# A scan of 16 chunks: half of a block inversion moved from VectorE to GpSimd, and its group norm spread over more chunks

## The chip, the cores and the metric

The kernel runs on one core of one Trainium2 chip. The metric is the device time of one execution in microseconds. Before the change three runs took 2829.87, 2831.05 and 2831.39 us, a median of 2831.05.

## What is computed

The reference is one inference step of a two-layer decoder trunk. In each layer the input is normed and projected; then an RWKV-7 time mixing over 8 heads of 64 and a windowed attention run side by side, their outputs are projected and added to the residual, and a gated feed-forward network follows. It is done for a prompt of 1024 tokens and for 8 single-token samples that share the weights. What matters here is the time mixing of the prompt, a recurrence over the tokens, followed by a norm within each head:

```python
def rwkv7_scan(r, decay, k, v, a_, b_, S0):
    def step(S, inp):
        r_t, w_t, k_t, v_t, a_t, b_t = inp
        sa = jnp.einsum('bhij,bhj->bhi', S, a_t)
        S = S * w_t[:, :, None, :] + sa[..., None] * b_t[:, :, None, :] + v_t[..., None] * k_t[:, :, None, :]
        y = jnp.einsum('bhij,bhj->bhi', S, r_t)
        return S, y
...
    mean = jnp.mean(y, axis=-1, keepdims=True)
    var = jnp.mean(jnp.square(y - mean), axis=-1, keepdims=True)
    yn = ((y - mean) * lax.rsqrt(var + LNX_EPS)).reshape(Bn, T, A_WIDTH)
    yn = yn * W['lnx_g'][l].astype(F32) + W['lnx_b'][l].astype(F32)
    bonus = (jnp.sum(rh * kh * W['r_k'][l].astype(F32), axis=-1, keepdims=True) * vh).reshape(Bn, T, A_WIDTH)
    out = (yn + bonus) * g.astype(F32)
```

## The kernel before

The kernel is written by hand for each engine: every engine has its own program, and named semaphore steps tie them together (`wait_ge(vector_steps, e.at("gone1_30"))` waits until VectorE has finished the step of that name). An engine runs its instructions strictly in the order in which they are written, so an instruction that waits holds everything behind it on that engine.

The recurrence runs in 16 chunks of 64 tokens, all heads at once. Within a chunk the tokens depend on each other through a triangular system of 64 unknowns for each head. The kernel inverts these systems ahead of the scan, in two halves: f = 0 serves chunks 0 to 7 and f = 1 chunks 8 to 15. For each half VectorE transposes the systems so that 128 pairs of 32x32 blocks lie side by side (`blocks_in`, L1286), inverts the blocks by elimination (`eliminate`, L1289 to L1298: 31 rounds of one product and one sum, each of (31-j)(j+1) elements, each waiting for the one before), and transposes the result back in three steps (`blocks_out` twice, L1302, and `corner_out`, L1307). TensorE then completes each 64x64 inverse chunk by chunk, one ahead: `corner_in` (L1994) needs `blocks_out(f, 1)`, `corner_back` (L2004) needs `corner_out(f)`. GpSimd zeroes one corner of the result (L560) when `blocks_out(f, 0)` is done.

In chunk n TensorE does, in order: the product with the state (L2051, which waits for `S_new` of chunk n-1), the Gram products of chunk n+1 (L1943), `corner_in` of n+1 (L1994), the solve (L2067), transposes of keys and, every second chunk, of values for later chunks (L1954, L1963), the new state (L2078), the output y (L2083, L2086), and two steps for chunk n+1 (L1976, L2004). ScalarE copies intermediate results from PSUM to SBUF, the output of each chunk into a token tile among them (L899). VectorE masks the Gram matrices (L1324) and updates the state in two instructions (`S_add` L1411, `S_new` L1413).

Every two chunks, 128 tokens are complete (m = 0 to 7). Their group norm goes through VectorE (mean L1333, centre L1335), ScalarE (squares L851), VectorE (variance L1342), ScalarE (root L856), VectorE (reciprocal L1348, scale L1355, gain L1357, bonus L1359), TensorE (transposes back, `tokens_back`, L2033) and VectorE (gate, L1366). Three tables at L320 say in which chunk n the parts for which m are issued:

```python
CENTRE_AT = {7: 0, 8: 1, 9: 2, 10: 3, 11: 4, 12: 5, 14: 6}
SQUARE_AT = {8: 0, 9: 1, 10: 2, 11: 3, 12: 4, 13: 5, 15: 6}
NORM_AT = {9: 0, 10: 1, 11: 2, 12: 3, 13: 4, 14: 5}
```

So no norm runs before chunk 7, and a norm is in progress in every chunk from 9 to 14. Five token tiles and five bonus tiles (L302, L303) hold what waits; some of them, the gain, the squares and the normed tiles lie where the elimination has worked, so they are free only after it. VectorE's order in a chunk (L1382 to L1417) is written out: the elimination's rounds for f = 1 are dealt over chunks 1 to 5 in the portions of the table at L1378, before and after the Gram masks; then the norm's parts; then the state update; then the bonus and the gate. After the last chunk VectorE norms m = 6 and 7 and goes on with the samples (L1541 to L1551); ScalarE waits for the gate of m = 5 (L905) and casts the first weights of the output projection (L608), and GpSimd subtracts to get their low parts (L509).

SyncE issues the loads; L449 to L452 load the norm's gain when the second elimination is done, and the sample states after it.

## Time and profile before

| | |
|---|---|
| profiled execution, its own time | 2831.24 us |
| its span | 2829.4 us |
| median of three runs | 2831.05 us |
| TensorE busy | 2711.2 us, 96% |
| VectorE busy | 1528.6 us, 54% |
| ScalarE busy | 851.5 us, 30% |
| GpSimd busy | 592.6 us, 21% |
| mean granted TensorE clock | 0.968 |

A row of a timeline gives the start in us from the span's start, the duration in us, the engine, the line of the kernel, the operation, what it writes and reads, the count of instructions merged, and in brackets how long the engine sat idle before it and which engine, tile and line released it. PE is TensorE, DVE is VectorE, ACT is ScalarE, POOL is GpSimd. In the view of stages each row has the stretch, its length, then busy time (and instructions) of PE, PE's weight load, DVE, ACT and POOL, the granted clock as a share of 2.4 GHz, and the DMA's share and rate. Layer 0's scan lies at about 424 to 546 us, layer 1's at about 1820 to 1942 us; both have the same order of instructions.

### The profile page before, as it was taken

To read this page: it belongs to the slowest core of one execution; us is meant where nothing else is said; L and a number is where in the kernel's file an instruction comes from. 1 tells how busy PE (TensorE), PEld (TensorE's weight loads), DVE (VectorE), ACT (ScalarE), POOL (GpSimd) and SP (SyncE) were. 2 spreads that over 40 slices of the span, in tenths; PEclk is the share of its full clock that TensorE was granted. 3 is DMA by queue.
4 is the path that set the end of the run, shared out by engine and by line. 5 is a ranking of instruction groups with operands and counts; after the bars stand their busy time and mean duration, and the time that the engine had idled before them with its cause. 6 is when DMAs were issued, how large, how long until landed. Compare 5 with 4: busy or idle time off the path is not lost.

```text
span 2829.4 us, 49249 instructions
## 1 busy us (share of the span) xinstructions
PE 2711.2 (96%) x20740; PEld 2570.8 (91%) x20740; DVE 1528.6 (54%) x2769; ACT 851.5 (30%) x1809; POOL 592.6 (21%) x293
## 2 busy tenths in 40 slices
PE   7999979799999999999999998888999999999998
PEld 7989757699999999999998896777999999999998
DVE  7684698856333333333477847888553333333334
ACT  4362355424111111111324624453321111111112
POOL 2111300223222222222221132003322222222223
PEclk9999969899999999999999998798999999999999
DMA  5102200322111111111231021014211111111111
GB/s 165 38 23 71 95 9 22 122 70 82 45 46 52 45 46 45 45 45 46 78 108 31 27 85 70 9 32 133 78 60 46 45 46 46 48 52 51 46 45 61
DMA packets 57738, 163.18 MB, mean 58 GB/s; under 512 B 9520, under 2 KB 24368, under 8 KB 56752
## 3 DMA queue, kind: packets, MB, share of 16 engines
q1 hardware_dynamic: 54064, 151.59, 16.8%
q0 software_dynamic: 3456, 8.45, 1.0%
q8 instruction: 165, 2.70, 0.4%
q14 instruction: 53, 0.43, 0.1%
HBM read 137.20 MB, written 21.77 MB: 56 GB/s over the span
## 4 chain that ended last, share of the span: by engine, by line
PE 77%; DVE 14%; ACT 5%; issue 3%; DMA 0%; SPq 0%; POOL 0%; DVEq 0%; ACTq 0%
PE bank L1686 22%; PE bank L1688 22%; PE bank L1687 22%; ACT a_scores L672 2%; PE bank L1943 1%; DVE a_stats L1137 1%; DVE a_scores L1134 1%; DVE a_stats L1139 1%; PE bank L2013 1%; DVE act_low L1023 1%; DVE proj L1216 1%; DVE n_square_sum L1058 1%; PE bank L2051 1%; PE bank L1708 1%; PE bank L2024 1%
## 5 line engine op out<-in xcount | busy, mean ns | idle before, releaser
L1686 PE MATMUL bank<-act_high,w_high 128*128 128x344 f32 x3504 | 1142.0, 326 | 20.6 <-DVE act_low L1023 13.4
L1688 PE MATMUL bank<-act_high,w_low 128*128 128x344 f32 x3504 | 1121.8, 320 | 0.0
L1687 PE MATMUL bank<-act_low,w_high 128*128 128x344 f32 x3504 | 1120.7, 320 | 0.0
L509 POOL TENSOR_TENSOR w_low<-w_raw,w_high 128x1024 fp32r<-128x1024 f32 x200 | 493.0, 2471 | 1753.9 <-ACT w_high L608 1745.8
L1686 PEld LDWEIGHTS bank<-act_high,w_high 128*128 128x128 f32 x3504 | 661.7, 189 | 40.7 <-POOL w_low L509 14.9
L1687 PEld LDWEIGHTS bank<-act_low,w_high 128*128 128x128 f32 x3504 | 660.1, 188 | 5.0 <-issue 2.4
L1688 PEld LDWEIGHTS bank<-act_high,w_low 128*128 128x128 f32 x3504 | 661.2, 189 | 0.0
L1634 DVE TENSOR_TENSOR resid<-bank,resid 128x344 f32<-128x344 f32 x528 | 270.6, 516 | 210.1 <-PE bank L1688 210.1
L608 ACT CAST w_high<-w_raw 128x1024 fp32r<-128x1024 f32 x200 | 206.4, 1043 | 527.0 <-PE bank L1688 527.0
L1686 PE MATMUL bank<-f_mid_high,w_high 128*128 128x344 f32 x1056 | 341.1, 323 | 4.0 <-DVE resid L1634 4.0
L1688 PE MATMUL bank<-f_mid_high,w_low 128*128 128x344 f32 x1056 | 339.7, 322 | 0.0
L1687 PE MATMUL bank<-f_mid_low,w_high 128*128 128x344 f32 x1056 | 336.9, 319 | 0.0
L1519 DVE TENSOR_TENSOR f_silu<-bank,s_rstd 128x344 f32<-128x344 f32 x132 | 68.1, 516 | 383.5 <-PE bank L1688 383.5
L1534 DVE TENSOR_TENSOR f_mid<-f_silu,bank 128x344 f32<-128x344 f32 x132 | 67.8, 514 | 343.6 <-PE bank L1688 343.1
L1686 PEld LDWEIGHTS bank<-f_mid_high,w_high 128*128 128x128 f32 x1056 | 198.6, 188 | 10.1 <-DVE resid L1634 9.7
L1688 PEld LDWEIGHTS bank<-f_mid_high,w_low 128*128 128x128 f32 x1056 | 198.5, 188 | 0.0
L1687 PEld LDWEIGHTS bank<-f_mid_low,w_high 128*128 128x128 f32 x1056 | 198.5, 188 | 0.0
L953 ACT CAST f_mid_high<-f_mid 128x344 fp32r<-128x344 f32 x132 | 63.4, 480 | 390.6 <-DVE f_mid L1534 390.6
L946 ACT ACTIVATE f_silu<-f_silu 128x344 f32<-128x344 f32 x132 | 64.9, 492 | 377.6 <-DVE f_silu L1519 377.5
L1216 DVE TENSOR_TENSOR proj<-bank,s_rstd 128x344 f32<-128x344 f32 x126 | 63.4, 510 | 158.8 <-PE bank L1688 157.9
L672 ACT ACTIVATE a_scores<-a_scores,a_stats 128x256 f32<-128x256 f32 (+1 forms) x128 | 61.8, 484 | 70.1 <-DVE a_stats L1142 70.1
L1539 DVE TENSOR_TENSOR f_mid_low<-f_mid,f_mid_high 128x344 fp32r<-128x344 f32 x132 | 67.7, 513 | 8.3 <-ACT f_mid_high L953 3.3
(274 smaller groups left out, 2755.5 us busy)
## 6 DMA issues: line engine op xcount, KB each, us to landing
w_raw<-wts SPq DMA_DIRECT2D x200, 512.0 KB, 3.6
resid<-x SPq DMA_DIRECT2D x3, 1376.0 KB, 9.5
att_high_keep<-a_high_tmp SPq DMA_DIRECT2D x8, 516.0 KB, 2.8
att_keep<-proj SPq DMA_DIRECT2D x8, 516.0 KB, 2.6
act_high<-att_high_keep POOLq DMA_DIRECT2D x2, 2064.0 KB, 9.2
act_low<-att_keep POOLq DMA_DIRECT2D x6, 688.0 KB, 4.8
x_keep<-resid SPq DMA_DIRECT2D x3, 1376.0 KB, 6.3
o_y<-resid SPq DMA_DIRECT2D x2, 1376.0 KB, 5.7
```

The source lines that it names most:

```text
L509: eng.tensor_tensor(wl[s][:, :], raw[s][:, :], wh[s][:, :].bitcast(F32), ALU.subtract).then_inc(w_low, 1)
L608: eng.copy(wh[s][:, :], raw[s][:, :]).then_inc(w_high, 1)
L672: a(v, v, ACT.Exp, bias=st(i, 1, j), accum_out=st(i, 3, j)).then_inc(scalar_steps, e.step())
L946: a(sil[:, c, :], sil[:, c, :], ACT.Silu).then_inc(scalar_steps, e.step(f"ff{i}_sil{j}{c}"))
L1216: tt(proj[:, k, cs(c)], bank[win_bank(u, c)][:, 0:CW], rstd[:, c, :], ALU.mult).then_inc(vector_steps, e.step(f"win_ev{u}{c}"))
L1519: tt(sil[:, c, :], bank[c][:, 0:CW], rstd[:, c, :], ALU.mult).then_inc(vector_steps, e.step(f"ff{i}_root{j}{c}"))
L1534: tt(midf[:, c, :], sil[:, c, :], bank[3 + c][:, 0:CW], ALU.mult).then_inc(vector_steps, e.step(f"ff{i}_mid{j}{c}"))
L1539: tt(ml[:, j, cs(c)], midf[:, c, :], mh[:, j, cs(c)].bitcast(F32), ALU.subtract).then_inc(vector_steps, e.step(f"ff{i}_low{j}{c}"))
L1634: tt(x[:, k, cs(c)], bank[(DOWN_LAST if i == NR - 1 else DOWN)[n % (4 if i == NR - 1 else 2)]][:, 0:CW], x[:, k, cs(c)], ALU.add).then_inc ...
L1686: mm(out, wh[s][:, wcols], act_h, start=start, stop=False)
L1687: mm(out, wh[s][:, wcols], act_l, start=False, stop=False)
L1688: return mm(out, wl[s][:, wcols], act_h, start=False, stop=stop)
```

## The change

The elimination of the half f = 1 leaves VectorE and is issued on GpSimd, all 31 rounds in one run, from the end of the input transpose in chunk 0. VectorE waits for it at the top of chunk 7 and does the three transposes of that half there. The half f = 0 stays as it was.

The norm is cut into more pieces (mean, centre, variance, scale, gain with bonus, gate), each with a table of its own, from chunk 2 on: m = 0 is normed by chunk 4, m = 1 by chunk 7, m = 2 to 5 by chunks 9, 11, 13 and 15. Token and bonus tiles are three instead of five and lie outside the elimination's area; gain, squares and normed tiles exist twice, one set in the area of f = 0 for m below 3, one in the area of f = 1 for the rest, so the gain is loaded twice. ScalarE takes the squares earlier in the chunk, and its token copies wait for the scale step of the tile's last user instead of the bonus step. After the last chunk the order is scale and gain for m = 6, mean and centre for m = 7, the gate for m = 6, and so on.

```diff
--- before.py
+++ after.py
@@ -299,11 +299,13 @@
         k_rows, b_rows = (lo, hi), (hi, lo)
 
         heads_of = lambda v: v.rearrange("p (g i) -> p g i", g=8)
-        yt = [at(f"y_tokens{m}", 512, (PJ + 12 * T + 512 * m, RING + 4608, RING + 6144)[max(m - 2, 0)]) for m in range(5)]
-        bv = [at(f"y_bonus_v{m}", 512, (PJ + 12 * T + 1536 + 512 * m, RING + 5120, RING + 5632)[max(m - 2, 0)]) for m in range(5)]
-        lgr = at("y_ln_gain", 512, RING + 7168)
-        ysq = at("y_squares", 512, RING + 7680)
-        yn = [at(f"y_normed{q}", 512, RING + 8192 + 512 * q) for q in range(2)]
+        yt = [at(f"y_tokens{m}", 512, PJ + 12 * T + 512 * m) for m in range(3)]
+        bv = [at(f"y_bonus_v{m}", 512, PJ + 12 * T + 1536 + 512 * m) for m in range(3)]
+        lgr = [at(f"y_ln_gain{w}", 512, RING + 4608 + 2560 * w) for w in range(2)]
+        ysq = [at(f"y_squares{w}", 512, RING + 5120 + 2560 * w) for w in range(2)]
+        yn = [[at(f"y_normed{w}{q}", 512, RING + 5632 + 2560 * w + 512 * q) for q in range(2)] for w in range(2)]
+        LATE = 3
+        set_of = lambda m: int(m >= LATE)
         ctok = at("y_bonus", 64, EX + 4320)[:, :].rearrange("p (m g) -> p m g", m=8)
         ymu, yss = at("y_mean", 8, EX + 4384), at("y_root", 8, EX + 4392)
...
@@ -317,9 +319,12 @@
         by4 = lambda v: v[:, 0:32].rearrange("p (k t) -> p k t", k=4)
 
 
-        CENTRE_AT = {7: 0, 8: 1, 9: 2, 10: 3, 11: 4, 12: 5, 14: 6}
-        SQUARE_AT = {8: 0, 9: 1, 10: 2, 11: 3, 12: 4, 13: 5, 15: 6}
-        NORM_AT = {9: 0, 10: 1, 11: 2, 12: 3, 13: 4, 14: 5}
+        MEAN_AT = {2: 0, 4: 1, 6: 2, 8: 3, 10: 4, 12: 5, 14: 6}
+        CENTRE_AT = {2: 0, 5: 1, 8: 2, 9: 3, 11: 4, 13: 5, 15: 6}
+        SQUARE_AT = {3: 0, 5: 1, 8: 2, 9: 3, 11: 4, 13: 5, 15: 6}
+        SCALE_AT = {4: 0, 6: 1, 9: 2, 10: 3, 12: 4, 14: 5}
+        GAIN_AT = {4: 0, 6: 1, 9: 2, 11: 3, 13: 4, 15: 5}
+        NORM_AT = {4: 0, 7: 1, 9: 2, 11: 3, 13: 4, 15: 5}
...
                 eng.wait_ge(vector_steps, e.at("k_up3"))
                 eng.dma_start(wg, row("wg").rearrange("p (w n) -> p w n", w=2)).then_inc(wg_in, e.load("wg_in", "wg_in"))
 
-                eng.wait_ge(vector_steps, e.at("gone1_30"))
-                eng.dma_start(lgr[:, :], row("lgr")).then_inc(lg_in, e.load("lg_in", "lg_in"))
+                eng.wait_ge(vector_steps, e.at("gone0_30"))
+                eng.dma_start(lgr[0][:, :], row("lgr")).then_inc(lg_in, e.load("lg_in", "lg_in"))
+                eng.wait_ge(pool_steps, e.at("gone1_30"))
+                eng.dma_start(lgr[1][:, :], row("lgr")).then_inc(lg_late_in, e.load("lg_late_in", "lg_late_in"))
                 eng.wait_ge(tensor_steps, e.at("z7"))
                 eng.dma_start(SD, row("states").rearrange("p (k b i) -> p k b i", k=4, b=8)).then_inc(state_in, e.load("state_in", "state_in"))
...
@@ -553,11 +560,24 @@
                 eng.wait_ge(shift_out, e.at("shift_out"))
                 eng.wait_ge(scalar_steps, e.at("exp_down0"))
                 eng.tensor_copy(pend, lw[:, :, :, 64]).then_inc(pool_steps, e.step("p_end"))
-                for f in range(2):
+                def corner_zero(f):
+
                     for h in range(2):
                         eng.wait_ge(vector_steps, e.at(f"T_out{f}0"))
                         eng.wait_ge(pool_steps, e.mine())
                         eng.memset(Tt[64 * h + 32:64 * h + 64, f, :, :, 0:32], 0.0).then_inc(pool_steps, e.step(f"T12_zero{f}{h}"))
+
+                corner_zero(0)
+                N, W = elim[1], inv[1][:, :].rearrange("p (t s) -> p t s", t=32)
+                eng.wait_ge(vector_steps, e.at("N_in1"))
+                for j in range(31):
+                    left, done = 31 - j, j + 1
+                    pr = prod[1][:, 0:left * done].rearrange("p (t s) -> p t s", t=left)
+                    eng.wait_ge(pool_steps, e.mine())
+                    eng.tensor_tensor(pr, bcast(N[:, 32 * j + j + 1:32 * j + 32], 2, done), bcast(W[:, j, 0:done], 1, left), ALU.mult).then_inc(pool_steps, e.step())
+                    eng.wait_ge(pool_steps, e.mine())
+                    eng.tensor_tensor(W[:, j + 1:32, 0:done], W[:, j + 1:32, 0:done], pr, ALU.add).then_inc(pool_steps, e.step(f"gone1_{j}"))
+                corner_zero(1)
 
                 def out_low(c, o):
 
...
@@ -873,6 +893,8 @@
                         corner(0, 1, 1)
                     if n % 2 == 0:
                         values(n + 1)
+                    if n in SQUARE_AT:
+                        y_square(SQUARE_AT[n])
                     if n + 1 < NCH:
                         corner(n + 1, 0, 0)
                         corner(n + 1, 1, 0)
@@ -885,16 +907,14 @@
                         keys(n + 1)
                     if n in SQUARE_AT:
                         y_root(SQUARE_AT[n])
-                    if n in CENTRE_AT:
-                        y_square(CENTRE_AT[n])
                     if n - 1 in (12, 13):
                         eng.wait_ge(vector_steps, e.at("y_gated2"))
                         out_high(0, 2 * n - 26)
                         out_high(0, 2 * n - 25)
                     eng.wait_ge(tensor_steps, e.at(f"y{n}"))
-                    if n in (10, 12, 14):
-                        eng.wait_ge(vector_steps, e.at(f"y_n{n // 2 - 5}"))
-                    of_head = yt[n // 2 % 5][HEAD[n % 2], :].rearrange("p (k h i) -> p h k i", k=4, h=2)
+                    if n in (6, 8, 10, 12, 14):
+                        eng.wait_ge(vector_steps, e.at(f"y_scaled{n // 2 - 3}"))
+                    of_head = yt[n // 2 % 3][HEAD[n % 2], :].rearrange("p (k h i) -> p h k i", k=4, h=2)
                     for h in range(2):
                         eng.copy(of_head[:, h], bank[5][HEAD[(n + h) % 2], 0:256].rearrange("p (k i) -> p k i", k=4)
                                  ).then_inc(scalar_steps, e.step(f"y_ev{n}" if h else None))
...
+
                     eng.wait_ge(scalar_steps, e.at(f"y_rt{m}"))
                     eng.reciprocal(yss[:, :], yss[:, :]).then_inc(vector_steps, e.step(f"y_rs{m}"))
                     if m == 0:
-                        eng.wait_ge(lg_in, e.at("lg_in"))
-                        eng.wait_ge(vector_steps, e.at("T_out10"))
+                        eng.wait_ge(vector_steps, e.at("T11_out0"))
+                    if m == LATE:
+                        eng.wait_ge(vector_steps, e.at("T11_out1"))
                     if m > 1:
                         eng.wait_ge(tensor_steps, e.at(f"yt{m - 2}"))
                     eng.wait_ge(vector_steps, e.at(f"y_rs{m}"))
-                    tt(heads_of(z[:, :]), heads_of(yt[m % 5][:, :]), bcast(yss[:, :], 2, HD), ALU.mult).then_inc(vector_steps, e.step(f"y_scaled{m}"))
+                    tt(heads_of(normed(m)[:, :]), heads_of(yt[m % 3][:, :]), bcast(yss[:, :], 2, HD), ALU.mult).then_inc(vector_steps, e.step(f"y_scaled{m}"))
+
+                def y_gain(m):
+
+                    z = normed(m)
+                    if m == 0:
+                        eng.wait_ge(lg_in, e.at("lg_in"))
+                    if m == LATE:
+                        eng.wait_ge(lg_late_in, e.at("lg_late_in"))
                     eng.wait_ge(vector_steps, e.at(f"y_scaled{m}"))
-                    tt(z[:, :], z[:, :], lgr[:, :], ALU.mult).then_inc(vector_steps, e.step(f"y_gain{m}"))
+                    tt(z[:, :], z[:, :], lgr[set_of(m)][:, :], ALU.mult).then_inc(vector_steps, e.step(f"y_gain{m}"))
                     eng.wait_ge(vector_steps, e.at(f"y_gain{m}"))
-                    tt(z[:, :], z[:, :], bv[m % 5][:, :], ALU.add).then_inc(vector_steps, e.step(f"y_n{m}"))
+                    tt(z[:, :], z[:, :], bv[m % 3][:, :], ALU.add).then_inc(vector_steps, e.step(f"y_n{m}"))
 
                 def y_gate(m):
 
...
@@ -1384,25 +1416,26 @@
                         grams(1)
                         bonus_v(0)
                         blocks_in(1)
-                    elif n < 6:
-                        eliminate(1, FIRST[2 * n - 2], FIRST[2 * n - 1])
-                    elif n == 6:
-                        corner_out(1)
+                    elif n == 7:
+                        eng.wait_ge(pool_steps, e.at("gone1_30"))
+                        blocks_out(1, 1)
+                    if n in CENTRE_AT and n not in MEAN_AT:
+                        y_centre(CENTRE_AT[n])
+                    if n in SCALE_AT:
+                        y_scale(SCALE_AT[n])
+                    if n in GAIN_AT:
+                        y_gain(GAIN_AT[n])
                     if 0 < n < NCH - 1:
                         grams(n + 1)
-                    if 0 < n < 5:
-                        eliminate(1, FIRST[2 * n - 1], FIRST[2 * n])
-                    elif n == 5:
-                        eng.wait_ge(vector_steps, e.at("gone1_30"))
-                        blocks_out(1, 1)
-                    elif n == 6:
+                    if n == 7:
                         blocks_out(1, 0)
-                    if n in NORM_AT:
-                        y_norm(NORM_AT[n])
+                        corner_out(1)
                     if n in SQUARE_AT:
                         y_variance(SQUARE_AT[n])
-                    if n in CENTRE_AT:
-                        y_centre(CENTRE_AT[n])
+                    if n in MEAN_AT:
+                        y_mean(MEAN_AT[n])
+                    if n == 2:
+                        y_centre(0)
                     eng.wait_ge(tensor_steps, e.at(f"s3_{n}"))
                     added = bank[6][:, 256:512].rearrange("p (k t) -> p k t", k=4)
                     if n:
...
@@ -1411,6 +1444,8 @@
                         tt(St[1 - n % 2], added, St[n % 2], ALU.add).then_inc(vector_steps, e.step(f"S_add{n}"))
                         eng.wait_ge(vector_steps, e.at(f"S_add{n}"))
                     tt(St[1 - n % 2], St[1 - n % 2] if n else added, bcast(pend[:, :, n], 2, 64), ALU.mult).then_inc(vector_steps, e.step(f"S_new{n}"))
+                    if n == 7:
+                        y_centre(2)
                     if n % 2 and n + 1 < NCH:
...
@@ -1538,14 +1573,17 @@
                     eng.wait_ge(scalar_steps, e.at(f"ff{i}_high{j}{c}"))
                     tt(ml[:, j, cs(c)], midf[:, c, :], mh[:, j, cs(c)].bitcast(F32), ALU.subtract).then_inc(vector_steps, e.step(f"ff{i}_low{j}{c}"))
 
-                y_norm(6)
+                y_scale(6)
+                y_gain(6)
+                y_mean(7)
                 y_centre(7)
                 y_gate(6)
                 eng.wait_ge(state_in, e.at("state_in"))
                 eng.wait_ge(scalar_steps, e.at("wdec"))
                 dec_in(0, 0)
                 y_variance(7)
-                y_norm(7)
+                y_scale(7)
+                y_gain(7)
                 dec_in(0, 1)
...
@@ -2089,7 +2127,8 @@
                         from_values(n + 1)
                         corner_back(n + 1)
                     if n in NORM_AT:
-                        eng.wait_ge(scalar_steps, e.at(f"bk_ev{n + 1}"))
+                        if more:
+                            eng.wait_ge(scalar_steps, e.at(f"bk_ev{n + 1}"))
                         tokens_back(NORM_AT[n])
 
```

## Rows read from the trace of the kernel before

**Rows 1.** Busy time by stage in layer 0 (us, busy of each engine, granted clock, DMA).
```profile
430.00:475.00 45.00, 41.21 (x946) 36.41 (x944) 38.98 (x88) 24.42 (x70) 1.39 (x2) 0.92 0.10 32
475.00:545.00 70.00, 59.85 (x1284) 52.24 (x1285) 53.12 (x109) 39.42 (x109) 6.27 (x8) 0.91 0.12 31
```

**Rows 2.** TensorE's timeline: the state product of chunks 8, 9, 10, 15; layer 1: 8, 15.
```profile
480.76 0.68 PE L2051 MATMUL bank<-c_S,ar_heads 64*64 64x64 f32 x16
...
487.00 0.68 PE L2051 MATMUL bank<-c_S,ar_heads 64*64 64x64 f32 x16
...
495.45 1.12 PE L2051 MATMUL bank<-c_S,ar_heads 64*64 64x64 f32 x16 [1.56 <-DVE c_S L1413]
...
539.04 0.68 PE L2051 MATMUL bank<-c_S,ar_heads 64*64 64x64 f32 x16 [0.63 <-DVE c_S L1413]
...
1876.64 0.68 PE L2051 MATMUL bank<-c_S,ar_heads 64*64 64x64 f32 x16
...
1934.02 0.68 PE L2051 MATMUL bank<-c_S,ar_heads 64*64 64x64 f32 x16 [0.87 <-DVE c_S L1413]
```

**Rows 3.** VectorE's groups by line from 487 to 539 us (busy us, mean ns).
```profile
L1324 DVE TENSOR_TENSOR c_gram<-bank,consts 128x512 f32<-128x512 f32 x12 | 7.7, 686 | 8.3 <-PE bank L1943 8.3
L1366 DVE SCALAR_TENSOR_TENSOR proj<-bank,params,proj 128x128 f32<-128x128 f32 x21 | 5.9, 342 | 0.0
L1355 DVE TENSOR_TENSOR y_normed<-y_tokens,y_root 128x512 f32<-128x512 f32 x6 | 4.2, 692 | 0.6
...
L1413 DVE TENSOR_TENSOR c_S<-c_S,c_P_end 128x256 f32<-128x256 f32 x6 | 2.5, 425 | 0.2
```

**Rows 4.** VectorE's timeline: first and last of 62 elimination steps, block transposes (start, us).
```profile
393.06 0.19 DVE L1296 TENSOR_TENSOR c_NT<-c_N,c_T 128x31 f32<-128x31 f32 x1
...
416.22 0.19 DVE L1298 TENSOR_TENSOR c_T<-c_T,c_NT 128x31 f32<-128x31 f32 x1
...
425.53 1.92 DVE L1286 STREAM_TRANSPOSE c_N<-c_NX 128x1024 f32<-128x1024 f32 x1
...
465.11 1.97 DVE L1302 STREAM_TRANSPOSE c_Tt<-c_T 128x1024 f32<-128x1024 f32 x1
...
1821.88 1.94 DVE L1286 STREAM_TRANSPOSE c_N<-c_NX 128x1024 f32<-128x1024 f32 x1
```

**Rows 5.** GpSimd by line (ns min/median/max), and a chain of six in its timeline.
```profile
L593 POOL TENSOR_TENSOR n_square_sum<-n_square_sum,n_squares x18: 912/926/937, 2793.7 to 2815.7; 128x344 f32<-128x344 f32 x18
...
L509 POOL TENSOR_TENSOR w_low<-w_raw,w_high x200: 2347/2403/4517, 7.6 to 2780.3; 128x1024 fp32r<-128x1024 f32 x100
...
L527 POOL TENSOR_TENSOR e_k_squared<-proj x8: 1898/1907/1907, 296.6 to 1705.8; 128x1032 f32<-128x1032 f32 x8
...
L555 POOL COPY c_P_end<-w_log_decay x2: 705/716/726, 369.7 to 1766.3; 128x64 f32<-128x64 f32 x2
...
2793.67 6.31 POOL L593 TENSOR_TENSOR n_square_sum<-n_square_sum,n_squares 128x344 f32<-128x344 f32 x6
```

**Rows 6.** VectorE and GpSimd side by side after layer 0's scan (timeline).
```profile
547.44 2.84 DVE L1335 SCALAR_TENSOR_TENSOR y_tokens<-y_mean,y_tokens 128x512 f32<-128x512 f32 x1
...
549.70 4.91 POOL L566 TENSOR_TENSOR act_low<-proj,act_high 128x344 fp32r<-128x344 f32 x4
...
551.24 1.25 DVE L1428 TENSOR_TENSOR d_t_a<-states,neg_kk 128x512 f32<-128x512 f32 x1
```

**Rows 7.** Busy time in chunks 9 and 10 (columns as in rows 1).
```profile
487.00:495.45 8.45, 6.89 (x162) 6.01 (x156) 6.26 (x12) 4.48 (x13) 0.00 (x0) 1.00 0.01 4
495.45:505.10 9.65, 8.01 (x152) 6.94 (x152) 7.78 (x17) 4.83 (x14) 0.75 (x1) 0.82 0.30 75
```

**Rows 8.** VectorE and TensorE right after the last chunk of layer 0 (timeline).
```profile
544.36 0.20 DVE L1348 RECIPROCAL y_root<-y_root 128x8 f32<-128x8 f32 x1
...
546.86 1.12 PE L2033 MATMUL bank<-consts,y_normed 128*128 128x128 f32 x4 [1.44 <-DVE y_normed L1359]
...
558.72 0.63 PE L2033 MATMUL bank<-consts,y_normed 128*128 128x128 f32 x4 [3.23 <-DVE y_normed L1359]
```

More of the change, by code:

```diff
@@ L1332, in y_centre @@
                         eng.wait_ge(vector_steps, e.at(f"y_centred{m - 1}"))
-                    eng.tensor_reduce(ymu[:, :], v, AX.X, ALU.add).then_inc(vector_steps, e.step(f"y_mu{m}"))
+                    eng.tensor_reduce(ymu[:, :], heads_of(yt[m % 3][:, :]), AX.X, ALU.add).then_inc(vector_steps, e.step(f"y_mu{m}"))
+                def y_centre(m):
+                    v = heads_of(yt[m % 3][:, :])
                     eng.wait_ge(vector_steps, e.at(f"y_mu{m}"))
@@ L2032, in tokens_back @@
                     for o in range(4):
-                        last = mm(bank[2][:, 128 * o:128 * o + 128], yn[m % 2][:, 128 * o:128 * o + 128], ident, is_transpose=True, start=True, stop=True)
+                        last = mm(bank[2][:, 128 * o:128 * o + 128], yn[set_of(m)][m % 2][:, 128 * o:128 * o + 128], ident, is_transpose=True, start=True, stop=True)
                     last.then_inc(tensor_steps, e.step(f"yt{m}"))
```

38 lines of the change are left out of this document (18 added, 20 removed).

## The prediction

> **What bounds the kernel now.** First I cut the span by stage. The change touches only the scan, once per layer, and there TensorE idles: it is busy 41.2 of 45.0 us in chunks 1 to 6 and 59.9 of 70.0 us after them, while VectorE is busy 39.0 and 53.1 us [rows 1]. Then I read, chunk by chunk, when TensorE begins the product with the state (L2051), the one step that cannot start before VectorE has written the new state. Chunk 8 begins at 480.76 and chunk 9 at 487.00: 6.24 us, with no wait. That is TensorE's own pace. Chunk 9 takes 8.45 us, and chunk 10 begins 1.56 us after TensorE ran dry, released by VectorE's state update. From chunk 8 to chunk 15 layer 0 needs 58.3 us and layer 1 needs 57.4 [rows 2]; seven chunks at 6.2 would be 43.4.
>
> VectorE's list for the chunks from 9 to 14 says what it does there: Gram masks, state updates, and in every chunk a whole group norm with its gate [rows 3]. Chunks 9 and 10 hold 6.26 and 7.78 us of VectorE work [rows 7], in an order in which the state update comes behind the norm. In chunks 1 to 5 the elimination of the second half plays the same part.
>
> A stall has a second price. In chunk 9 the granted clock is 1.00 and TensorE is busy 6.89 us; in chunk 10, after the 1.56 us idle, it is 0.82, a mixture of the two levels 2.4 and 1.2 GHz, and like work takes 8.01 us [rows 7]: 1.1 us more.
>
> **Part 1: the elimination on GpSimd.** It is 31 rounds of a product and a sum over (31-j)(j+1) elements: 2 x 5456 = 10912 elements in 62 instructions, each waiting for the one before. VectorE alone needs 23.35 us for it (393.06 to 416.41) [rows 4]. On GpSimd a two-input operation has a median of 926 ns for 344 elements (L593) and of 2403 ns for 1024 (L509): 2.17 ns an element and 0.18 us besides. Six that wait on each other take 6.31 us, so 0.15 us of gap each [rows 5]. The sum is 62 x 0.325 + 10912 x 0.00217 = 20.2 + 23.7 = 43.8 us.
>
> The trace shows no two-input operation of GpSimd this small, broadcast or in rows this short. Below, the product of a tile with itself (L527, 1907 ns) is cheaper than one of two tiles by 0.5 ns an element; for the 31 products that takes off some 2.7 us. Above, the copy of 64 spread elements (L555) takes 716 ns [rows 5]; as a floor under every small operation it makes 62 x (0.716 + 0.145) = 53.4 us. I take 43.8, for L593 is the same operation with the same wait. The Trainium skill (GPSIMD Engine Reference, section 3.1) has an elementwise two-input operation 1.96 times as long on GpSimd as on VectorE; an estimate by that page is 1.96 x 23.35 = 45.8 us, and the whole time would be 4 us above my sum.
>
> **Part 2: the two engines collide.** A VectorE operation with both inputs in SBUF took 2.84 us, in place of 0.69 [rows 3], while GpSimd ran a 2.35 us subtraction; three more took 1.25 to 1.42 beside four GpSimd subtractions of 344 elements, which took 4.91 us in place of 4 x 0.926 [rows 6]. GpSimd lost 1.21 us to 3 x 0.69 = 2.07 us of VectorE work, 58%. In chunks 1 to 6 VectorE has 14 such operations: six multiplications of the state (0.425) and, for m = 0 and 1, centre, scale, gain and bias (0.69): 8.05 us [rows 3]. GpSimd loses 0.58 x 8.05 = 4.7 us; the bounds are 0 and 8.05. With part 1, F = 48.5 us from the input transpose to the last round. VectorE waits at each of the 14 for up to one GpSimd operation, 0.7 us. Before chunk 7 this costs nothing in the sum, since GpSimd is later anyway.
>
> **Part 3: chunk 7.** The input transpose ends at 425.53 + 1.92 = 427.45 in layer 0 and at 1823.82 in layer 1 [rows 4]; GpSimd ends at 475.9 and 1872.3. VectorE stands on that wait at the top of chunk 7, and behind it are the transpose that TensorE's corner needs, the Gram mask of chunk 8, two more transposes and the state update. Three transposes of 1.97 [rows 4] and a mask of 1.3 [rows 3], back to back, are some 7.0 us; then come TensorE's corner product, 0.5, and the token transposes, 1.1 at the low clock [rows 8]: 8.6 us. Chunk 8 begins at 484.5 and 1880.9, against 480.76 and 1876.64 [rows 2], some 4 us later. This stretch can't shrink without end: of the 3.8 us of TensorE's idling in chunks 1 to 6 [rows 1] perhaps 2 can go, so chunk 8 begins no earlier than 478.8 and 1874.6. SyncE's queue also waits for the last round, before the late gain and the states; both are wanted only chunks later. The memsets of the second half follow on GpSimd under chunk 7's own transposes.
>
> **Part 4: chunks 8 to 14.** A norm now spreads over two chunks. Chunk 10 with one norm is 7.78 us of VectorE; a second mask and state update add 2.2: 10 us in two chunks of TensorE's 6.2 and 6.8 (the odd ones carry the token transposes, 0.6). ScalarE squares before the corner copies and no longer stands in front of the token copies; the three token buffers wait on the scale step, done a chunk or more before. So 4 x 6.2 + 3 x 6.8 = 45.2 us, to which I add 1.2 for the low clock after chunk 7 and 1.0 for waits that I don't see: 47.4. Chunk 15 begins at 531.9 and 1928.3, against 539.04 and 1934.02 [rows 2]: 7.1 and 5.7 us earlier.
>
> **Part 5: after the scan.** The sixth norm's (m = 5) token transposes and gate move from chunk 14 to behind chunk 15. Today the next norm starts at 544.36. Then VectorE first waits for TensorE's last product (546.86 - 1.44 = 545.42), the transposes (1.12) [rows 8] and the gate (four passes, 1.1 [rows 3]): 547.6, so 3.2 us later. Nothing hides it: TensorE waits 3.23 us for that same chain at 558.72 [rows 8]. ScalarE's first weight cast waits for this gate too, with GpSimd's subtraction behind it.
>
> **Sum.** Layer 0: -7.1 + 3.2 = -3.9. Layer 1: -5.7 + 3.2 = -2.5. Together -6.4 us on the profiled execution's 2831.24 us (its span 2829.4 and 1.8 around it; 0.2 above the median of the runs): 2825. In general the change is 2F - 103.4 us: level at F = 51.7.
>
> **Rivals.** *GpSimd is quick.* VectorE's operations fall into its gaps, F = 43.8 and the change is -15.8: 2815. The 0.15 us gaps [rows 5] speak for it, [rows 6] against. With less still, part 3's limit leaves -20.
>
> *Full exclusion.* GpSimd loses all 8.05 us, F = 51.9 and nothing is left: 2831. The first case of [rows 6] speaks for it, where VectorE waited out the whole subtraction; the 58% speak against. This is what the Trainium skill states (SBUF — State Buffer, section "Who interferes with whom"): a VectorE operation with two SBUF inputs and a GpSimd one that reads SBUF hold each other off for a whole instruction.
>
> *Small operations are slow* (slower than before). The copy's 716 ns [rows 5] is a floor per read and not the price of its stride; F = 53.4 + 4.7 = 58.1 and TensorE waits at chunk 7's corner: +12.8, 2844. It decides from F = 51.7. For it speaks that L555 is nearest in size; against it, that L593 and L509 extrapolate to 0.25 us at 31 elements.
>
> *Half the gain.* Some piece of the norm stands before the state update as today, and of the 12 to 13 us per layer in part 4 half comes: +6.2, 2837. The 10 us of work in 13 speak against it.
>
> That VectorE would not be relieved can't be: the instructions are gone from it.
>
> **How the numbers follow.** Forecast (F 46 to 51, so 2820 to 2830) 0.35; quick 0.22; full exclusion 0.15; slow 0.18; half the gain 0.10. A measurement of this kernel tells 0.2%, 5.7 us, from no change. Faster: the quick case and six tenths of the forecast, 0.43. Slower: nearly all of the slow and half-gain cases, 0.27. Same: the rest of the forecast and most of full exclusion, 0.30. With both ends of F the range 2812 to 2844 holds 8 in 10.
>
> **What would show it.** In the changed profile: 62 GpSimd operations from 427.5, ending near 476; VectorE idle some 5 us at the top of chunk 7, released by GpSimd; chunk 8 beginning near 484.5; then L2051 every 6.2 or 6.8 us without a wait for the state; the next norm some 3 us after the last state update. The prediction is wrong if GpSimd ends before 470 or after 481, if chunks 9 to 14 still take over 7.5 us, or if the state updates of chunks 2 to 6 hold TensorE up.

## The result, and the profile after

The changed kernel takes 2799.4 us (median of 4 runs, 2798.25 to 2800.93) against 2830.5 (4 runs, 2829.87 to 2831.39): a ratio of 0.9892, 95% interval 0.9878 to 0.9906, or 31.1 us less. Its profiled execution took 2800.22 us, with a span of 2798.4. The prediction said 2825, 2812 at the lowest.

Read first the scan by stages, as in [rows 1]. The columns are: stretch, its length, busy time of PE, PEld, DVE, ACT and POOL with the number of instructions, granted clock, DMA share, GB/s.

```profile
430.00:475.00 45.00, 44.27 (x1053) 39.43 (x1054) 31.21 (x51) 28.25 (x80) 33.27 (x56) 0.96 0.09 32
430.48:477.30 46.82, 45.11 (x1064) 39.99 (x1060) 33.48 (x54) 29.38 (x83) 34.25 (x56) 0.97 0.09 31
477.30:522.24 44.94, 43.95 (x1062) 38.79 (x1061) 36.30 (x76) 31.11 (x88) 3.30 (x4) 1.00 0.07 19
```

TensorE is now busy 44.27 of the 45.0 us in which it was busy 41.2. The second line runs from the state product of chunk 1 to that of chunk 8, the third from there to that of chunk 15: 44.94 us where layer 0 needed 58.3 [rows 2], at a granted clock of 1.00 throughout. In layer 1 these seven chunks take 44.97 (1859.76 to 1904.73) in place of 57.4. Of the 13.3 us that this stretch of layer 0 lost, half is idle time and half is TensorE's own busy time, 50.56 us before at a clock of 0.91 and 43.95 now at 1.00. TensorE's rows show no wait for the state any more. The state products of chunks 7, 8 and 15, and the one wait of more than 0.3 us that is left, which is for a transpose:

```profile
469.43 0.68 PE L2089 MATMUL bank<-c_S,ar_heads 64*64 64x64 f32 x16
476.34 0.44 PE L2042 MATMUL bank<-c_Z,c_T 32*32 32x32 f32 x16 [0.98 <-DVE c_T L1327]
477.30 0.68 PE L2089 MATMUL bank<-c_S,ar_heads 64*64 64x64 f32 x16
522.24 0.68 PE L2089 MATMUL bank<-c_S,ar_heads 64*64 64x64 f32 x16
```

(L2051 of before is L2089 here; L1324, L1366, L1355 and L1413 are L1344, L1399, L1380 and L1446.) Chunk 7 takes 7.87 us; from chunk 8 on even chunks take 6.1 and odd ones, which carry token transposes, 6.8.

Now GpSimd, some of the 62 operations of the elimination in layer 0, in order of time. After the start come microseconds, engine, line, operation and operands; brackets hold the idle time before it.

```profile
426.97 0.23 POOL L577 TENSOR_TENSOR c_NT<-c_N,c_T 128x31 f32<-128x31 f32 x1 [5.30 <-DVE c_N L1306]
...
441.96 0.97 POOL L577 TENSOR_TENSOR c_NT<-c_N,c_T 128x252 f32<-128x252 f32 x1
...
445.32 0.62 POOL L577 TENSOR_TENSOR c_NT<-c_N,c_T 128x256 f32<-128x256 f32 x1
446.01 0.73 POOL L579 TENSOR_TENSOR c_T<-c_T,c_NT 128x256 f32<-128x256 f32 x1
446.82 0.63 POOL L577 TENSOR_TENSOR c_NT<-c_N,c_T 128x255 f32<-128x255 f32 x1
...
451.22 0.92 POOL L577 TENSOR_TENSOR c_NT<-c_N,c_T 128x240 f32<-128x240 f32 x1
452.22 1.02 POOL L579 TENSOR_TENSOR c_T<-c_T,c_NT 128x240 f32<-128x240 f32 x1
...
466.75 0.25 POOL L579 TENSOR_TENSOR c_T<-c_T,c_NT 128x31 f32<-128x31 f32 x1
```

From 426.97 to 467.00 is 40.0 us, where 48.5 were predicted. The gaps are 0.07 to 0.08 us (445.32 + 0.62 to 446.01). A VectorE operation with two SBUF inputs meets some of the 62: 441.96 took 0.97 in place of 0.62 beside the centre of m = 0, and 451.22 and 452.22 were stretched beside its scale and gain. VectorE's own list around those three and at chunk 7:

```profile
441.76 0.69 DVE L1358 SCALAR_TENSOR_TENSOR y_tokens<-y_mean,y_tokens 128x512 f32<-128x512 f32 x1
...
450.75 0.94 DVE L1380 TENSOR_TENSOR y_normed<-y_tokens,y_root 128x512 f32<-128x512 f32 x1
451.80 0.89 DVE L1390 TENSOR_TENSOR y_normed<-y_normed,y_ln_gain 128x512 f32<-128x512 f32 x1
452.72 1.07 DVE L1392 TENSOR_TENSOR y_normed<-y_normed,y_bonus_v 128x512 f32<-128x512 f32 x1
...
468.08 0.42 DVE L1446 TENSOR_TENSOR c_S<-c_S,c_P_end 128x256 f32<-128x256 f32 x1
468.43 1.94 DVE L1322 STREAM_TRANSPOSE c_Tt<-c_T 128x1024 f32<-128x1024 f32 x1
471.25 1.29 DVE L1344 TENSOR_TENSOR c_gram<-bank,consts 128x512 f32<-128x512 f32 x2 [0.89 <-PE bank L1981]
472.46 1.98 DVE L1322 STREAM_TRANSPOSE c_Tt<-c_T 128x1024 f32<-128x1024 f32 x1
474.30 1.99 DVE L1327 STREAM_TRANSPOSE c_T<-c_T 128x1024 f32<-128x1024 f32 x1
476.14 0.42 DVE L1444 TENSOR_TENSOR c_S<-bank,c_S 128x256 f32<-128x256 f32 x1
```

VectorE reaches the wait for GpSimd at 468.43, 1.4 us after the last round: it does not wait there at all. Last the tail, in which TensorE waits at 541.95 as it did at 558.72 [rows 8]:

```profile
525.72 0.42 DVE L1444 TENSOR_TENSOR c_S<-bank,c_S 128x256 f32<-128x256 f32 x1 [0.57 <-PE bank L2116]
527.38 1.13 DVE L1399 SCALAR_TENSOR_TENSOR proj<-bank,params,proj 128x128 f32<-128x128 f32 x4 [0.78 <-PE bank L2071]
528.42 0.20 DVE L1372 RECIPROCAL y_root<-y_root 128x8 f32<-128x8 f32 x1
```

```profile
541.95 0.63 PE L2071 MATMUL bank<-consts,y_normed 128*128 128x128 f32 x4 [3.26 <-DVE y_normed L1392]
```

The next norm starts 6.18 us after chunk 15's state product (522.24 to 528.42; before, 539.04 to 544.36 = 5.32, and predicted 8.6). To TensorE's last wait it is 19.71 us, as before (539.04 to 558.72 = 19.68).

### The profile page after: what moved, and what is told of

It reads as the page before. It is cut to its first block, busy times and chain, and to the rows that moved or that the text cites. A ratio compares the mean times of both kernels' runs of the same rounds, so it can differ in the third digit from the quotient of the medians.

```text
span 2798.4 us, 49263 instructions
## 1 busy us (share of the span) xinstructions
PE 2695.7 (96%) x20740; PEld 2558.4 (91%) x20740; DVE 1490.0 (53%) x2645; ACT 850.3 (30%) x1809; POOL 665.6 (24%) x417
## 4 chain that ended last, share of the span: by engine, by line
PE 81%; DVE 11%; ACT 5%; issue 2%; DMA 0%; SPq 0%; DVEq 0%; ACTq 0%
PE bank L1724 23%; PE bank L1726 23%; PE bank L1725 23%; ACT a_scores L692 2%; DVE a_stats L1157 1%; DVE a_scores L1154 1%; PE bank L1981 1%; DVE a_stats L1159 1%; PE bank L2051 1%; DVE act_low L1043 1%; PE bank L2116 1%; DVE proj L1236 1%; PE bank L1746 1%; PE bank L2089 1%; PE bank L2062 1%
```

## The experiments

The theory after the result: the time is a sum of three things that don't touch each other, namely when GpSimd ends, the pace of chunks 8 to 14, and the tail; the prediction had the mechanism and put too much on each of the three. The rival: the formula holds but for one term, GpSimd's time. Beside these stand rivals on what the two halves of the change are worth alone. ScalarE's earlier squares belong to every kernel below but the first and were not tried alone; before the change TensorE waits 6.5 us for the state and 1.2 for ScalarE in chunks 8 to 14 of layer 0, which speaks against them as the main cause and doesn't rule them out. Each kernel is the changed one with the edit shown, unless said otherwise.

**1. The move alone.** The kernel before, with this:

```diff
-                    elif n < 6:
-                        eliminate(1, FIRST[2 * n - 2], FIRST[2 * n - 1])
-                    elif n == 6:
-                        corner_out(1)
+                    elif n == 7:
+                        eng.wait_ge(pool_steps, e.at("gone1_30"))
+                        blocks_out(1, 1)
                     if 0 < n < NCH - 1:
                         grams(n + 1)
-                    if 0 < n < 5:
-                        eliminate(1, FIRST[2 * n - 1], FIRST[2 * n])
-                    elif n == 5:
-                        eng.wait_ge(vector_steps, e.at("gone1_30"))
-                        blocks_out(1, 1)
-                    elif n == 6:
+                    if n == 7:
                         blocks_out(1, 0)
+                        corner_out(1)
```

and GpSimd's loop as in the change; norms and buffers stay as before.

> The elimination of the second half on GpSimd as in the changed kernel, its three transposes in chunk 7, but the norms as before: whole, from chunk 7 on, five token buffers. Theory 1 (the gain is made after chunk 8, by the pieces; the move only makes room for them): chunk 8 begins 1 to 3 us earlier than before, since mean and centre of m = 0 join the three transposes in chunk 7, and chunks 8 to 15 take 57 to 58 us as before; total 2824 to 2829. Theory 2 (the gain is that 23.35 us leave VectorE): chunk 8 begins 3.5 us earlier and chunks 8 to 15 shorten by most of 13 us; total 2800 to 2808. Beside: with only the state updates against it GpSimd's rounds should end sooner than the 40.0 us of the changed kernel; if each VectorE operation holds it up by 0.3 us as in the changed kernel's rows, 37.5 to 38.5 us.

**2. The pieces alone.** The tables of the norm, three buffers and two sets as in the change; the elimination back on VectorE in chunks 1 to 5, at the places that it had before.

> The norms in pieces from chunk 2 with three buffers as in the changed kernel, but the elimination of the second half on VectorE in chunks 1 to 5 as before. Theory 1 (two separate terms): chunks 8 to 15 take 45 us as in the changed kernel, 13 us less than before, but the pieces and gates of m = 0 and 1, some 10.9 us of VectorE, come on top of 39.0 busy us in the 45.0 of chunks 1 to 6, so chunk 8 begins 5 to 8 us later than before; total 2814 to 2822. Theory 2 (the pieces pay only where the move has made room): the delay of chunks 1 to 6 eats all of the 13 us; total 2828 to 2836. Theory 3 (the pieces are all of it): 2800 to 2806.

Measured: the move alone 2829.4 us (ratio to before 0.9997, interval 0.9988 to 1.0006), the pieces alone 2826.8 (0.9987, 0.9978 to 0.9997). Both together give 0.9892: alone the first half gives 0.6 us, which is no difference that can be told, and the second 3.2. The two stretches of layer 0 (chunk 1 to chunk 8, chunk 8 to chunk 15) show why. Before:

```profile
431.04:480.76 49.72, 45.87 (x1056) 40.54 (x1052) 42.06 (x92) 27.85 (x78) 1.89 (x2) 0.94 0.09 29
480.76:539.04 58.28, 50.56 (x1079) 44.02 (x1073) 46.23 (x94) 32.80 (x91) 2.53 (x3) 0.91 0.07 18
```

The move alone:

```profile
429.67:478.40 48.73, 45.66 (x1056) 40.56 (x1052) 24.48 (x37) 27.60 (x77) 31.34 (x56) 0.94 0.09 30
478.40:534.60 56.20, 49.06 (x1073) 42.63 (x1073) 46.79 (x95) 33.29 (x92) 2.59 (x3) 0.94 0.08 18
```

The pieces alone:

```profile
430.17:491.95 61.78, 50.47 (x1064) 44.29 (x1061) 50.95 (x110) 29.65 (x83) 1.89 (x2) 0.87 0.08 24
491.95:536.88 44.93, 43.93 (x1061) 38.79 (x1060) 35.57 (x74) 31.16 (x88) 3.24 (x4) 1.00 0.07 19
```

Read the fourth busy time, DVE. The move takes it in the first stretch from 42.06 to 24.48 us, and the stretch shrinks by 1 us only, for TensorE needs 45 anyway and the three transposes crowd chunk 7 (TensorE waits 1.61 us for the state behind it). The second stretch, where the whole norms stand, changes little: 56.20 for 58.28, and in layer 1 57.52 for 57.38. The pieces do the reverse: the second stretch falls to 44.93, the changed kernel's figure to 0.01, and the first grows by 12.1, which takes nearly all of the 13.4 back. So theory 1 of the first text holds, 0.4 us over its range. Of the second text theory 2 holds in kind (the pieces pay only where the move has made room), 1.2 us under its range, and theory 1 falls: it priced the first stretch at 5 to 8 us more, and of the 12.1 that came, 4.6 are TensorE's own busy time at a clock of 0.87 in place of 0.94. It is the interplay that pays: the move empties the first half, and the norms, begun in chunk 2, fill it.

The move alone also gives GpSimd's time with only the state updates against it: 426.16 to 463.27, 37.1 us, under the 37.5 to 38.5 expected. Taking the shortest of each of the 62 operations over both layers of three traces (this one and two of the changed kernel) gives 31.8 us of operations, of which the products are 15.15 and the sums 16.6; with 4.8 to 4.9 us of gaps GpSimd undisturbed would need 36.6. The state updates cost 0.5, the norm's eight operations 3 more.

**3. GpSimd late by 8.5 us.**

```diff
+                for j in [15] * 12:
+                    pr = prod[1][:, :].rearrange("p (t s) -> p t s", t=16)
+                    eng.wait_ge(pool_steps, e.mine())
+                    eng.tensor_tensor(pr, bcast(N[:, 32 * j + j + 1:32 * j + 32], 2, 16), bcast(W[:, j, 0:16], 1, 16), ALU.mult).then_inc(pool_steps, e.step())
                 for j in range(31):
```

> The changed kernel with 12 more products of 256 elements on GpSimd ahead of the first round, 12 x (0.63 + 0.08) = 8.5 us, so that its last round ends about where the prediction put it: 48.5 us after the input transpose. Nothing else is changed, and the products' result is overwritten. Theory 1 (only GpSimd's time and two allowances were mis-sized): VectorE waits some 7 us in chunk 7, for 1.4 of the 8.5 are slack, and TensorE runs at the low clock behind it for 1 us; 7 to 8 us per layer on the changed kernel's 2799.4, so 2813 to 2816. Theory 2 (the prediction's formula holds but for F): 2830.5 + 2 x 48.5 - 103.4 = 2824. Theory 3 (GpSimd's end is not what sets chunk 8, something else is): under 2806.

Measured: 2814.1 us (ratio 0.9941, 0.9926 to 0.9956), where theory 1 had 2813 to 2816 and the prediction's formula 2824. GpSimd ends at 475.14, 48.3 us after its start at 426.82. VectorE and TensorE at chunk 7:

```profile
475.17 1.91 DVE L1326 STREAM_TRANSPOSE c_Tt<-c_T 128x1024 f32<-128x1024 f32 x1 [6.28 <-POOL c_T L583]
...
479.89 2.00 DVE L1331 STREAM_TRANSPOSE c_T<-c_T 128x1024 f32<-128x1024 f32 x1
```

```profile
477.13 0.64 PE L2036 MATMUL bank<-c_Tt,c_NX 32*32 32x32 f32 x16 [5.93 <-DVE c_Tt L1326]
477.70 1.12 PE L2109 MATMUL bank<-c_SA,c_Tt 64*64 64x64 f32 x16
...
483.04 0.44 PE L2046 MATMUL bank<-c_Z,c_T 32*32 32x32 f32 x16
...
484.00 0.68 PE L2093 MATMUL bank<-c_S,ar_heads 64*64 64x64 f32 x16
```

This is the case that the prediction described, and chunk 8 begins at 484.00, where part 3 said 484.5. What follows is not the 47.4 us of part 4: chunk 15 begins at 528.93, 44.93 later. The windows of chunk 7 after the wait, whole and its first 4 us, and of chunk 8 show where the low clock went:

```profile
477.10:481.10 4.00, 3.97 (x48) 3.46 (x50) 4.00 (x4) 1.50 (x5) 0.95 (x1) 0.50 0.66 265
477.10:484.00 6.90, 6.87 (x125) 6.01 (x125) 6.67 (x8) 3.49 (x10) 1.90 (x2) 0.70 0.38 153
484.00:490.10 6.10, 5.84 (x149) 5.19 (x148) 5.24 (x13) 4.15 (x12) 0.00 (x0) 1.00 0.03 7
```

It lies inside chunk 7 (0.50, that is 1.2 GHz, up to 481.10 and 0.70 over the whole), beside VectorE's transposes, and is over before chunk 8. It isn't quite free there: the last transpose ends at 481.89, and TensorE, busy 6.87 of the 6.90 us, comes to the product that needs it at 483.04. In the changed kernel TensorE is there first and waits 0.98 us.

**4. Whole norms, one in two chunks.**

```diff
-        CENTRE_AT = {2: 0, 5: 1, 8: 2, 9: 3, 11: 4, 13: 5, 15: 6}
+        CENTRE_AT = {2: 0, 4: 1, 6: 2, 8: 3, 10: 4, 12: 5, 14: 6}
...
-        GAIN_AT = {4: 0, 6: 1, 9: 2, 11: 3, 13: 4, 15: 5}
+        GAIN_AT = {4: 0, 6: 1, 8: 2, 10: 3, 12: 4, 14: 5}
```

with three other tables to match, and mean and centre issued together behind the masks.

> The changed kernel with each norm whole again: mean and centre of m in chunk 2m + 2, variance in 2m + 3, scale, gain, bias and gate in 2m + 4, so one norm in two chunks but not cut over them. Theory 1 (what counts is one norm in two chunks of TensorE, about 10 us of VectorE in 12.9; where it is cut matters little): chunks 8 to 15 within 2 us of 45, total 2799 to 2804. Theory 2 (the cut is what counts: an even chunk holds 2.3 + 1.3 + 1.4 + 0.9 us ahead of and with its state update, about all of a chunk of 6.1, and the state comes late): each even chunk 0.5 to 1.5 us longer, 6 of them per layer; total 2805 to 2817.

Measured: 2804.0 us (0.9901, 0.9883 to 0.9918). Chunk 7, chunk 8, and the rest to chunk 15:

```profile
469.51:478.76 9.25, 6.51 (x153) 5.62 (x153) 9.11 (x13) 4.04 (x12) 1.89 (x2) 1.00 0.36 139
478.76:486.91 8.15, 7.90 (x152) 6.90 (x153) 6.13 (x11) 4.65 (x14) 0.00 (x0) 0.80 0.02 5
486.91:525.82 38.91, 38.14 (x914) 33.70 (x913) 30.90 (x60) 27.00 (x77) 4.34 (x5) 1.00 0.09 22
```

From chunk 9 on it takes 38.91 us, and the changed kernel 38.81 (483.43 to 522.24). The cut as such is worth nothing there; one norm in two chunks does it, theory 1, though the total lies at the upper end of its range. Where the cut pays is chunk 7: the gate of m = 1, now ahead of the three transposes, and the variance of m = 2 make VectorE busy 9.11 of 9.25 us, and chunk 8 then runs at 0.80. These two chunks cost 3.4 us a layer more than in the changed kernel; the tail, which has no gate of m = 5 in it, takes 17.82 us in place of 19.71 and gives back half of that.

**5. The sixth gate back in chunk 14.**

```diff
-        GAIN_AT = {4: 0, 6: 1, 9: 2, 11: 3, 13: 4, 15: 5}
-        NORM_AT = {4: 0, 7: 1, 9: 2, 11: 3, 13: 4, 15: 5}
+        GAIN_AT = {4: 0, 6: 1, 9: 2, 11: 3, 13: 4, 14: 5}
+        NORM_AT = {4: 0, 7: 1, 9: 2, 11: 3, 13: 4, 14: 5}
```

> The changed kernel, but gain, bias, token transposes and gate of the sixth norm (m = 5) back in chunk 14. Theory 1 (part 5 of the prediction: behind chunk 15 they cost 3.2 us per layer with nothing to hide them): 2792 to 2794. Theory 2 (the tail has not grown, since chunk 15 now runs at the high clock and the token transposes and the gate are done 0.9 us later at most; 2.5 us more of VectorE work in chunk 14 make the state of chunk 15 late by about as much): 2797 to 2801, no difference that can be told, with chunk 15 begun 0 to 1.5 us later and the tail 0.5 to 1.5 us shorter.

Measured: 2799.0 us (0.9887, 0.9872 to 0.9902) beside the changed kernel's 2799.2 in the same set: no difference, theory 2. Chunk 14 takes 6.71 in place of 6.12, and from chunk 15's state product to TensorE's last wait it is 19.47 us in place of 19.71 (522.24 to 541.71). In layer 1 it is 18.67 in place of 20.06, but that figure isn't steady: two more profiles of the changed kernel (8 and 10) have 21.54 there.

**6. GpSimd late by 15 us.** As in 3, with 22 products.

> The changed kernel with 22 more products of 256 elements ahead of the first round on GpSimd, 22 x (0.63 + 0.06) = 15.2 us, so that its last round ends some 55 us after the input transpose. Theory 1 (the slope of 2 us per us of GpSimd in one layer holds, from the 2814.1 at 48.3 us; the point of no gain lies near 56): 2814.1 + 2 x 6.9 = 2828, between 2825 and 2831. Theory 2 (the prediction's line, level at 51.7): 2837. Theory 3 (a longer wait of TensorE costs more than its length, since the chunks behind it then run at the low clock): over 2831, with chunk 8 longer than 6.2.

Measured: 2826.7 us (0.9988, 0.9979 to 0.9997). GpSimd takes 55.4 us, 7.1 more than in 3, for 12.6 us of time: 1.8 per us. (In layer 0 chunk 1 took 8.92 us in place of 7.58, which gave GpSimd more time.) Theory 1. The 3.3 us that are left are used up at 55.4 + 3.3 / 1.8 = 57 us. Chunk 8 takes 6.14 us after a wait of TensorE of 11.6 us (13.0 in layer 1), twice that of experiment 3, so theory 3 falls.

**7 and 9. Another order in chunk 7.** The first kernel does this, with one of the two memsets behind the transpose moved to VectorE; the second also puts the gate of m = 1 in chunk 8.

```diff
                     if n == 7:
-                        blocks_out(1, 0)
                         corner_out(1)
...
                     if n == 7:
+                        blocks_out(1, 0)
+                        eng.wait_ge(vector_steps, e.mine())
+                        eng.memset(Tt[96:128, 1, :, :, 0:32], 0.0).then_inc(vector_steps, e.step("T12_zero11"))
                         y_centre(2)
```

> The changed kernel with another order in chunk 7: the transpose that TensorE's next corner needs comes second, and the one that nobody needs before the following chunk comes behind the state update; one of the two memsets behind it goes to VectorE, so that they run side by side. Theory 1 (in chunk 7 the three transposes hold the state update up, and TensorE waits 0.98 us in layer 0 for the third): chunk 7 shrinks from 7.87 to 6.8, chunk 8 stays within 0.3 of 6.13; 1 us per layer, total about 2797.4. Theory 2 (the wait moves into chunk 8, where TensorE's product of the corrected state needs the zeroed corner): chunks 7 and 8 together stay at 14.0, total 2799 to 2800.

> The reordered chunk 7 as in the run before it, and the token transposes and the gate of the second norm (m = 1) moved from chunk 7 to chunk 8, because there TensorE's next keys product waited 1.3 to 1.6 us for that gate, which stood behind the transpose and the memset. Theory 1 (that wait was the whole loss): chunk 7 takes 6.1 to 6.3 us, chunk 8 6.8 to 7.3, together 13.0 to 13.5 in place of the changed kernel's 14.0; total 2797 to 2799, less than a measurement tells from the changed kernel's 2799.2. Theory 2 (VectorE's transpose and memset behind the state update hold TensorE up in chunk 8 whatever the gate does, through the zeroed corner or the next Gram mask): the two chunks take over 14 us, total over 2800.

Measured: 2802.1 us (0.9906, 0.9894 to 0.9919) and 2807.9 (0.9921, 0.9908 to 0.9933). The second is 9.9 us slower than the changed kernel beside it. The first is 2.9 us longer by its median, but its five executions (2800.6 to 2811.2) overlap with those of the changed kernel (2796.0 to 2801.5). Its profiled execution was its longest, 2811.2; the reading is from layer 1. There chunk 7 shrinks to 7.01 us as hoped, and chunk 8 takes 10.17: TensorE's keys product waits for the gate, which now stands behind the transpose and the memset. Chunk 9 takes 8.85 in place of 6.82, with TensorE busy throughout at a clock of 0.73.

```profile
1870.71 0.76 PE L1994 MATMUL bank<-consts,bk_heads 128*128 128x128 f32 x4 [1.57 <-DVE proj L1399]
```

```profile
1876.49:1885.34 8.85, 8.85 (x160) 7.81 (x156) 3.97 (x7) 5.09 (x15) 0.00 (x0) 0.73 0.01 2
```

These three chunks lose 5.2 us in this one layer, more than the 2.9 by which the median is longer. So the rows show how this execution lost its time, and what the four shorter ones lost stays open.

With the gate moved, the next in that line is late: ScalarE's copy of the values must wait until VectorE has read the same bank for the bonus, and TensorE waits for ScalarE.

```profile
480.58 0.58 ACT L846 COPY c_SA_V<-bank 64x512 f32<-64x512 f32 x1 [2.47 <-DVE y_bonus_v L1409]
```

```profile
483.06 1.12 PE L2118 MATMUL bank<-c_SA_V,c_BK_t 128*64 128x64 f32 x16 [2.39 <-ACT c_SA_V L903]
```

Of the first text neither range holds; of the second theory 2 does, by another road than either text named. No version here beats the changed kernel.

**8 and 10. The changed kernel again**, beside sets 5 to 7 and beside 9:

> The changed kernel once more, beside which the three others of this set are read: 2799 to 2800.

> The changed kernel once more, beside the run before it: 2799 to 2800.

2799.2 us (0.9890, 0.9877 to 0.9904) and 2798.0 (0.9881, 0.9866 to 0.9896).

## Why the prediction was wrong

It said faster, and the gain is five times the one it gave. Three terms of its sum failed: part 1's price of GpSimd's operations and gaps (43.8 us, measured 36.6), which put a wait at the top of chunk 7 that isn't there; part 4's allowances of 1.2 and 1.0 us, of which nothing came; and part 5's 3.2 us for the tail, of which nothing came in this profile either. One of its own signs of being wrong came true: GpSimd ended at 467.0, before 470. Point by point:

**What bounds the kernel: right.** VectorE's list held the state up in chunks 9 to 14 and in chunks 1 to 5, and TensorE's own pace is 6.1 to 6.8. Experiments 1 and 2 show each half of it alone.

**Part 1, GpSimd's own time: mis-sized, 43.8 for 36.6.** The operations were put at 34.8 us (43.8 less 62 gaps of 0.145) and take 31.8. The products are the cheaper kind, 0.62 against 0.73 us at 256 elements; the prediction saw that in L527, put 2.7 us on it, and left it in the bound. The gaps were put at 9.0 us from six operations that took 6.31 [rows 5], and are 4.8. The copy's floor of 0.716 us [rows 5] doesn't exist here: 31 elements take 0.23 to 0.27. The Trainium skill (GPSIMD Engine Reference, section 3.1) has 1.96 times VectorE's time, measured at 2048 elements, by which an estimate was 45.8 us; the runs show 1.57 undisturbed and 1.71 as it ran (36.6 and 40.0 to 23.35).

**Part 2, the collision: near in size, and not a share.** 3.5 us for 4.7, or 43% of the 8.05 us of VectorE's work, not 58%; nine of the 62 operations lost 0.3 to 0.5 us each and four 0.1 or less. The rows show what sets the loss. The operation that starts second loses what is left of the other one, less 0.14 us: GpSimd's of 451.22 began 0.47 us before VectorE's of 450.75 ended and lost 0.33; VectorE's of 451.80 began 0.34 before that one ended and lost 0.20. So it is in all 26 GpSimd operations of both layers that began 0.15 us or more before the end of a running VectorE operation with two SBUF inputs (0.13 to 0.14 us less than what was left), and the nine other profiles with this loop show the same. The Trainium skill (SBUF — State Buffer, "SBUF: two separate sides") has whichever of the two starts first hold the other off for the whole instruction. The trace agrees. Full exclusion as the rival reckoned it, 8.05 us, still didn't come, since an operation that starts in the middle of the other loses only the rest.

Together F, GpSimd's time, is 40.0 and not 48.5, under the 43.8 of the quickest case.

**Part 3, chunk 7: right in size, where it applied.** With F at 48.3 (experiment 3) chunk 8 begins at 484.00, 8.9 us after GpSimd's end; 484.5 and 8.6 were said. The parts of the 8.6 were luck: the token transposes took 0.66 us and not 1.1, and it was TensorE's own work at the low clock, not VectorE's list, that ended last. With F at 40.0 the wait isn't there. The floor, 478.8, was too high: chunk 8 begins at 477.30. From chunk 1 to chunk 8 TensorE's idling fell from 3.85 to 1.71 us, the 2 that were said; the rest is 0.8 us less of busy time, at a clock of 0.97 for 0.94, and a chunk 1 that began 0.6 earlier.

**Part 4: the sum right, the allowances wrong.** 4 x 6.2 + 3 x 6.8 = 45.2; measured 44.94 and 44.97. The 1.2 for a low clock and 1.0 for unseen waits never came behind chunk 8's start, not even after a wait of 5.9 us (experiment 3) or about twice that (experiment 6): the low clock ended inside chunk 7, and its price lies in the 8.9 us that were measured there. Elsewhere it does reach on: in experiment 7, behind waits in chunk 8, it cost 2 us in chunk 9.

**Part 5, the tail: +3.2 said, 0.0 and -0.4 came** (layer 1: 1904.73 to 1924.79 against 1934.02 to 1954.52). The two later profiles of the changed kernel have +1.0 in layer 1. The 8.6 us from chunk 15's state product to the next norm came as 6.2. Of the difference 1.35 us are durations read from rows at 0.80, while part 4 of the same forecast had taken away the stalls behind which that clock stood: the last two products and the token transposes (1.12, and 0.66 now). Another 0.97 is a wait of TensorE for ScalarE, whose squares now come behind the copy that TensorE needs. The last window of chunk 15 and these rows, before and after:

```profile
539.04:546.00 6.96, 4.02 (x80) 3.47 (x80) 3.84 (x10) 3.41 (x12) 3.23 (x4) 0.80 0.75 214
```

```profile
541.26 0.68 PE L2067 MATMUL bank<-c_SA,c_Tt 64*64 64x64 f32 x16 [1.55 <-ACT c_SA L870]
...
544.31 1.12 PE L2086 MATMUL bank<-c_S,ar_heads 64*64 64x64 f32 x16
```

```profile
522.24:529.00 6.76, 3.71 (x89) 3.09 (x84) 5.24 (x11) 3.78 (x11) 3.23 (x4) 1.00 0.94 256
```

```profile
523.49 0.68 PE L2105 MATMUL bank<-c_SA,c_Tt 64*64 64x64 f32 x16 [0.57 <-ACT c_SA L890]
...
526.08 0.68 PE L2124 MATMUL bank<-c_S,ar_heads 64*64 64x64 f32 x16
```

The 0.9 us by which the next norm is still later is made up again behind it, where the collisions of VectorE and GpSimd fall on other operations than before; one that cost 0.74 us is gone. Before and after:

```profile
553.74 1.42 DVE L1430 TENSOR_TENSOR states<-states,d_decay 128x512 f32<-128x512 f32 x1
```

```profile
537.71 0.68 DVE L1465 TENSOR_TENSOR states<-states,d_decay 128x512 f32<-128x512 f32 x1
```

That they fall so is luck and no part of the forecast. Experiment 5 finds nothing to gain in the tail.

**The sum.** By the formula F = 40.0 gives -23.4, but part 3's floor stops it. The prediction put that floor at -20; its own terms give -18.5 (58.3 - 47.4 + 2 - 3.2 = 9.7 us in layer 0, and 8.8 in layer 1). The two profiles account for the miss directly. The way to chunk 8 changed by -3.5 us in layer 0 and, counted from chunk 1, by -2.5 in layer 1, where +3.7 and +4.3 were said: 13.9 us of the miss. Chunks 8 to 14 are 2.5 and 2.4 us shorter than the 47.4 said, and the tails 3.2 and 3.6 shorter than forecast: 11.7 us. Outside the scans and their tails 1.1 us are lost again; the profiles don't show to what. Experiment 3 is the cross-check: with F as predicted the kernel gains 15.9 us and not 6.4, so the allowances alone make 9.5. So 14 to 15 us of the miss are F and 10 to 12 the allowances.

**Rivals and range.** Of the rivals, *quick* came nearest, and part 3's floor made the range's low end; but it changed F and kept the allowances, so the range varied one term of three. *Slow* and *full exclusion* fell with the rows of GpSimd, *half the gain* with TensorE's 44.94 us and with experiment 4: even whole norms, at one in two chunks, keep the pace. The point of no gain, said to be F = 51.7, lies near 57 (experiment 6).
